# Hybrid decoder layer on one core: router logits in four column groups, shared expert's up projection in eight parts

## The chip, the core and the metric

The kernel runs on one core of a Trainium2 chip. The core has TensorE (PE, matmuls), VectorE (DVE), ScalarE (ACT), GpSimd (POOL) and SyncE (SP, which here issues most of the DMAs). Each engine runs its own instruction list in order; the lists are tied together by semaphores, which one engine raises and another waits on. Matmuls read SBUF and write PSUM, which has eight banks of 512 fp32 columns on 128 partitions.

The metric is the time of one execution in microseconds (us), the median of several runs. Traces come from one profiled execution.

## What is computed

One layer: an input LayerNorm, three parallel token mixers (convolution, gated recurrence, sparse attention) with gates, an output projection, a second LayerNorm, then a mixture of experts, and a last LayerNorm. The change lies in the first part of the mixture of experts, for 256 tokens of width 1024:

```python
def moe(x, router_w, router_b, w_gu, w_dn, ws_gu, ws_dn):
    ...
        scores = jax.nn.sigmoid((xb @ router_w).astype(jnp.float32))      # 32 experts
        _, sel = lax.top_k(scores + router_b.astype(jnp.float32), TOPK_EXPERTS)   # 4 of them
        w = jnp.take_along_axis(scores, sel, axis=-1)
        w = w / jnp.sum(w, axis=-1, keepdims=True) * ROUTE_SCALE
        ...
        a_s, u_s = jnp.split(xb @ ws_gu, 2, axis=-1)                      # shared expert, 256 hidden
        return routed + (jax.nn.silu(a_s) * u_s) @ ws_dn
```

## The kernel before

The order on every engine is written out by hand; there is no scheduler. The 256 tokens are two blocks (b = 0, 1) of 128. A matmul of fp32 data is recorded as two passes, each with its weight load, so 8 matmuls give 16 passes.

**Up to the change.** The output projection (`tokm`, L1157) makes four products of 512 columns: two halves of block 0, then two of block 1. DVE adds each to the residual `h` (L1005) and takes statistics, then normalises the block (`layer_norm`, L730 to L745, with one small power on POOL). PE transposes the normalised block (`transpose_h`, L1143) into PSUM, eight tiles of 128x128. ACT and DVE copy it into `hT` (L509, L511, L1012), which the matmuls of router and shared expert read. ACT also rounds `h` to `h_high` (L665), and DVE puts the remainder `h - h_high` in the place of `h` as `h_low` (L1017), which later feed the gather.

**Around the change**, PE's list is: transposes of block 0 (they stand in the midst of the output projection); a quarter of the shared expert's up projection (`shared_up(0, 0)`); transposes of block 1; router logits; `shared_up(1, 0)`; two small transposes of the scores; `shared_up(0, 1)`; the ranks of the selected tokens within their expert (L1397 to L1401); `shared_up(1, 1)`; gather. In `shared_up(g, b)`, g = 0 is the half that goes through silu, g = 1 the half that multiplies it, b the token block, and each call has two feature blocks f of eight matmuls. The products lie in banks 0 and 1, which most of the kernel's earlier products share in turns: `start_turn` waits until a bank has been emptied, and `s_turn` counts finished turns. SP, too, waits on that counter before it overwrites a weight slot.

The router's logits are formed with experts on 32 partitions and tokens on 256 columns: `feat` (L1149) accumulates eight matmuls over the model width, with 32 columns of router weights `rw` as the stationary side. ACT takes their sigmoid (L667), PE turns the scores to token-major form (L1392), DVE copies them (L1022), adds the bias, finds the top four and forms `sel` (L1023 to L1031), then gates. After the ranks, DVE forms the one-hot matrices (`find_slots`, L1047) that the gather multiplies with, and the hidden values `hid_s` of the shared expert (L1060).

**After it.** The gather (L1413) picks each expert's tokens; the shared expert's down projection (L1471) starts the sums in banks 4 to 7; then 16 expert pairs follow, each with up (L1449), down (L1464) and add (L1434). The weights of each pair are loaded by SP into nine slots, as slots come free.

Other lines that are named: L1185 is an early product in two groups of 64 output partitions (`lo` is 0 or 64), each with its own 64 columns of weights:

```python
                for lo in (0, 64):
                    ins = T.matmul(banks(0)[lo:lo + 64, 0:SEQ], wI[:, k, NH_I + 3 * P:N_IDX_COLS], hT[:, k, :],
                                   start=(k == 0), stop=(k == KD - 1))
```

Of the kernel before, what the change touches and what calls it, by code (L numbers as in the profile page):

```python
# [68 lines left out]
def build(nc, x, ln_in_g, ln_in_b, w_in, b_in, conv_dw, conv_b, conv_ln_g, conv_ln_b, w_conv_proj,  # L69
# [7 lines left out]
    with ctx:  # L77
# [3 lines left out]
        def sem(name):  # L81
            return ctx.enter_context(nc.semaphore(name))
# [101 lines left out]
        xT = area(2208, 3, KD, 2 * CAP)  # L184
        hid = area(5280, F_E)
        silu_e = area(5536, F_E)
        scores_T = silu_e
        at = EXTRA + 3 * SLOT
        rw = area(at, KD, NE)
        h_high = exact_area("h_high", at + 256, TB, D)  # L190
# [10 lines left out]
        wsum = area(at + 624, TB)  # L201
        cmax = area(at + 626, 1)
        slot_info = area(at + 628, 2, 2)
        assert at + 632 <= POOL_F
        hidT = consts[:, 3:5, :].rearrange("p a t -> p (a t)")
        iota_t = consts[:, 5:7, :].rearrange("p a t -> p (a t)")
        count = sb("count", [1, 1], I32)
# [3 lines left out]
        def banks(a, n=1):  # L211
            return ps[:, a:a + n, :].rearrange("p b n -> p (b n)")
# [32 lines left out]
        s_mg = sem("merged_ready"); s_rs = sem("mix_residual_ready")  # L245
        s_gb2 = sem("ln_mix_params_loaded"); s_gb3 = sem("ln_ffn_params_loaded")
        s_h2 = sem("h2_ready"); s_h2Tp = sem("h2T_in_psum"); s_h2T = [sem("h2T_block0_ready"), sem("h2T_block1_ready")]
        s_ro = sem("router_loaded"); s_rl = sem("router_logits_ready"); s_rsg = sem("router_scores_ready"); s_rst = sem("router_scores_token_major")
        s_sel = sem("selection_ready"); s_rk = sem("ranks_ready"); s_cnt = sem("count_ready")
        s_hh = sem("h2_high_ready"); s_hl = sem("h2_low_ready"); s_hr = sem("h2_restored")  # L250
        s_ssl = sem("shared_silu_ready"); s_sh = sem("shared_hidden_ready"); s_sdn = sem("shared_down_ready")
# [245 lines left out]
        def _(act):  # L497
# [7 lines left out]
            def hT_out(ready, done, b):  # L505

                act.wait_ge(ready, b + 1)
                if b == 0:
                    nc.scalar.copy(hT[:, :, 0:P], banks(2, 2).rearrange("p (k t) -> p k t", k=KD)).then_inc(done[0], 1)  # L509
                else:  # L510
                    nc.scalar.copy(hT[:, 0:4, P:SEQ], banks(4).rearrange("p (k t) -> p k t", k=4)).then_inc(done[1], 1)  # L511
# [148 lines left out]
                branch_gate(2, m)  # L660


            for b in range(TB):
                hT_out(s_h2Tp, s_h2T, b)
                nc.scalar.copy(h_high[:, b, :], h[:, b, :]).then_inc(s_hh, 1)  # L665
            act.wait_ge(s_rl, 1)
            nc.scalar.activation(scores_T[0:NE, :], banks(2)[0:NE, 0:SEQ], ACT.Sigmoid).then_inc(s_rsg, 1)  # L667
            act.wait_ge(s_turn, T_SH + 1)
            nc.scalar.activation(silu_s.rearrange("p f t -> p (f t)"), banks(T_SH % 2), ACT.Silu).then_inc(s_ssl, 1)
            act.wait_ge(s_ssl, 1)  # L670
            act.sem_inc(s_free[T_SH % 2], 1)

            def take_xT(n):
                act.wait_ge(s_xp, n + 1)
# [29 lines left out]
        def _(dve):  # L704
# [10 lines left out]
            def link(ins):  # L715
                step(ins)
                sync()
# [278 lines left out]
                merge(2, m)  # L996


            for b in range(TB):
                for half in range(2):  # L1000
                    n = 2 * b + half
                    t = T_OUT + n
                    dve.wait_ge(s_turn, t + 1)
                    hh = h[:, b, half * 512:(half + 1) * 512]
                    V.scalar_tensor_tensor(hh, hh, 2 * ALPHA, banks(t % 2), ALU.mult, ALU.add).then_inc(s_rs, 1)  # L1005
                    dve.wait_ge(s_rs, n + 1)
                    dve.sem_inc(s_free[t % 2], 1)
                    step(V.bn_stats(stats[:, 2 * b + half, :], hh))

                layer_norm(h[:, b, :], b, s_h2, eps=4 * EPS, stats_done=True, gb_ready=((s_gb2, 32), (s_gb2, 32)))  # L1010
            dve.wait_ge(s_h2Tp, 2)
            V.tensor_copy(hT[:, 4:8, P:SEQ], banks(5).rearrange("p (k t) -> p k t", k=4)).then_inc(s_h2T[1], 1)  # L1012


            for b in range(TB):
                dve.wait_ge(s_hh, b + 1)
                V.tensor_tensor(h_low[:, b, :], h[:, b, :], h_high[:, b, :].bitcast(F32), ALU.subtract).then_inc(s_hl, 1)  # L1017

            dve.wait_ge(s_rst, 1)
            dve.wait_ge(s_ro, 32)  # L1020
            dve.wait_ge(q_g, 6)
            link(V.tensor_copy(scores.rearrange("p b e -> p (b e)"), banks(4)[:, 0:2 * NE]))  # L1022
            link(V.tensor_tensor(biased, scores, rb.rearrange("p (o e) -> p o e", o=1).to_broadcast((P, TB, NE)), ALU.add))  # L1023
            for b in range(TB):
                step(V.max(top8[:, b, :], biased[:, b, :]))
# [18 lines left out]
            def find_slots(g):  # L1044
                full = (P, 4, CAP)
                for b in range(TB):
# [10 lines left out]

            dve.wait_ge(s_ssl, 1)
            dve.wait_ge(s_turn, T_SH + 2)
            V.tensor_tensor(hid_s.rearrange("p f t -> p (f t)"), silu_s.rearrange("p f t -> p (f t)"), banks((T_SH + 1) % 2),  # L1060
                            ALU.mult).then_inc(s_sh, 1)

            link(V.tensor_scalar(g_over, rank_in, float(CAP), None, ALU.is_ge))
# [66 lines left out]
        def _(pe):  # L1130
# [3 lines left out]
            def start_turn(t):  # L1134
                if turns_on[t % 2]:
                    pe.wait_ge(s_free[t % 2], turns_on[t % 2])
                turns_on[t % 2] += 1
# [8 lines left out]
            def feat(dst, w, c0, m=P, src=hT, nk=KD):  # L1146

                for k in range(nk):
                    ins = T.matmul(dst, w[:, k, c0:c0 + m], src[:, k, :], start=(k == 0), stop=(k == nk - 1))  # L1149
                return ins  # L1150
# [214 lines left out]

            def shared_up(g, b):
                t = T_SH + g
                if b == 0:  # L1370
                    start_turn(t)
                w = slot(I_SGU, KD, 512)
                for f in range(2):
                    for k in range(KD):
                        ins = T.matmul(banks(t % 2)[:, f * SEQ + b * P:f * SEQ + (b + 1) * P],  # L1375
                                       w[:, k, (2 * g + f) * P:(2 * g + f + 1) * P], hT[:, k, b * P:(b + 1) * P],
                                       start=(k == 0), stop=(k == KD - 1))
                if b == 1:
                    ins.then_inc(s_turn, 1)

            arrived(pe, I_SGU)
            pe.wait_ge(s_h2T[0], 1)
            shared_up(0, 0)
            transpose_h(s_h2, s_h2Tp, 1)

            pe.wait_ge(s_ro, 32)
            pe.wait_ge(s_h2T[1], 2)
            feat(banks(2)[0:NE, 0:SEQ], rw, 0, m=NE).then_inc(s_rl, 1)
            shared_up(1, 0)
            pe.wait_ge(s_rsg, 1)  # L1390
            for b in range(TB):
                ins = T.transpose(banks(4)[:, b * NE:(b + 1) * NE], scores_T[0:NE, b * P:(b + 1) * P], consts[0:NE, 0, 0:NE])  # L1392
            ins.then_inc(s_rst, 1)
            shared_up(0, 1)

            pe.wait_ge(s_sel, 1)
            T.matmul(banks(3)[:, 0:NE], before, sel[:, 0, :], start=True, stop=True)  # L1397
# [2 lines left out]
            for b in range(TB):  # L1400
                ins = T.matmul(banks(3)[:, 64:64 + NE], ones, sel[:, b, :], start=(b == 0), stop=(b == 1))  # L1401
            ins.then_inc(s_rk, 1)
            shared_up(1, 1)

            def gather(n):

# [10 lines left out]
            def find_slot_info(p):  # L1417
                g = p // 2
                pe.wait_ge(s_oh, g + 1)
                for b in range(TB):  # L1420
                    for e in range(2):
                        c = (2 * (p % 2) + e) * CAP
                        ins = T.matmul(banks(2)[e * CAP:(e + 1) * CAP, 0:2], one_hot[g % 2][:, b, c:c + CAP].bitcast(F32),  # L1423
                                       gate_tok[:, b, 2 * p + e, :], start=(b == 0), stop=(b == 1))
                ins.then_inc(s_gt, 1)
# [46 lines left out]
                                       w_sdn[:, f, half * 512:(half + 1) * 512], start=(f == 0), stop=False)  # L1472
                return ins

            pe.wait_ge(s_sh, 1)
            pe.wait_ge(s_hl, TB)
            gather(0)
            find_slot_info(0)
            arrived(pe, I_SDN)
            w_sdn = slot(I_SDN, 2, D)  # L1480
            shared_down(0)
# [80 lines left out]
```

## Time and profile before

| | us |
|---|---|
| median of 3 runs (636.04 to 637.18) | 637.04 |
| the profiled execution | 635.36 |
| its span, first to last instruction | 633.6 |
| PE busy in the span | 596.4 (94%) |
| PE weight loads (beside the matmuls) | 402.6 (64%) |
| DVE busy | 265.0 (42%) |
| ACT busy | 116.1 (18%) |
| POOL busy | 25.7 (4%) |

How to read it: busy time is a share of the whole span and says little of a single stretch. The chain of waits follows the last instruction backwards, at each step to what released it; a piece of that chain is time that counts. The timeline lists instructions in order of time; in square brackets stands how long the engine had been idle before, and what ended that. The end of a matmul is modelled, so a group's duration includes the tail of its last pass. The slices are 40 equal parts of the span, 15.84 us each.

### The profile page before, as it was taken

What the parts mean: (1) busy time and instruction counts of PE and PEld (TensorE: products, weight loads), DVE (VectorE), ACT (ScalarE), POOL (GpSimd) and SP (SyncE); (2) the same over time, 40 slices, a digit from 0 to 9 for tenths busy, and PEclk for the clock granted to TensorE, in tenths of its full rate; (3) what the DMA queues carried; (4) which work ended last, traced back from release to release, by engine and by line L of the source; (5) the groups of instructions that cost most, each with busy time, mean ns of one, the idle gap of its engine ahead of it and who ended that gap; (6) DMA issues with size and microseconds to landing.
All of it is one profiled execution on the core that took longest, in us unless ns stands there. A gap on an engine that the chain in (4) does not pass through costs nothing.

```text
span 633.6 us, 7281 instructions
## 1 busy us (share of the span) xinstructions
PE 596.4 (94%) x3047; PEld 402.6 (64%) x3047; DVE 265.0 (42%) x524; ACT 116.1 (18%) x221; POOL 25.7 (4%) x37
## 2 busy tenths in 40 slices
PE   1999999999999999999999999999999999999990
PEld 0888888856799998888845854444455444444330
DVE  4305899779798932311133422121212122111226
ACT  0311111752312220000001301111111111111110
POOL 5010000000000001000000000000000000000001
PEclk9999999999999999999999999999999999999996
DMA  8994745132300059376097148999999999999611
GB/s 285 388 381 173 271 177 185 47 145 107 133 1 1 1 190 340 118 267 222 13 389 284 45 141 334 395 394 393 395 394 393 394 394 393 394 393 394 251 55 67
DMA packets 64965, 154.23 MB, mean 243 GB/s; under 512 B 1614, under 2 KB 2756, under 8 KB 64932
## 3 DMA queue, kind: packets, MB, share of 16 engines
q1 hardware_dynamic: 62868, 147.11, 62.7%
q0 software_dynamic: 1488, 4.62, 2.2%
q10 hardware_dynamic: 576, 2.03, 1.0%
q8 instruction: 25, 0.41, 0.3%
q14 instruction: 8, 0.07, 0.0%
HBM read 152.69 MB, written 1.06 MB: 243 GB/s over the span
## 4 chain that ended last, share of the span: by engine, by line
PE 88%; DVE 5%; ACT 3%; DMA 2%; issue 1%; POOL 0%; POOLq 0%; ACTq 0%; DVEq 0%
PE ps L1149 35%; PE ps L1449 17%; PE ps L1464 9%; PE ps L1413 5%; PE ps L1157 5%; PE ps L1434 5%; PE ps L1288 2%; DMA consts<-in_c_f 2%; PE ps L1375 2%; PE ps L1471 1%; PE ps L1261 1%; PE ps L1143 1%; PE ps L1423 1%; ACT pool L582 1%; PE ps L1494 1%
## 5 line engine op out<-in xcount | busy, mean ns | idle before, releaser
L1149 PE MATMUL ps<-hT,ring 128*128 128x256 f32 x864 | 192.0, 380 | 0.3 <-DVEq L889 0.3
L1149 PEld LDWEIGHTS ps<-hT,ring 128*128 128x128 f32 x864 | 163.0, 190 | 23.6 <-issue 2.2
L1449 PE MATMUL ps<-ring,pool 128*64 128x512 f32 x320 | 70.4, 592 | 0.0
L1097 DVE TENSOR_TENSOR y_low<-ps,y_high 128x512 fp32r<-128x512 f32 x32 | 22.1, 692 | 78.4 <-ACT y_high L690 78.4
L1449 PEld LDWEIGHTS ps<-ring,pool 128*64 128x64 f32 x320 | 23.5, 137 | 45.2 <-issue 45.2
L1082 DVE SCALAR_TENSOR_TENSOR pool<-pool,ps 128x256 f32<-128x256 f32 x16 | 7.7, 480 | 99.8 <-ACT pool L683 99.8
L837 DVE SCALAR_TENSOR_TENSOR pool<-pool 128x256 f32<-128x256 f32 x120 | 47.8, 475 | 0.3
L1149 PE MATMUL ps<-pool,ring 128*128 128x256 f32 x192 | 45.4, 379 | 0.0
L1449 PE MATMUL ps<-pool 128*64 128x512 f32 x192 | 42.3, 593 | 0.0
L1149 PEld LDWEIGHTS ps<-pool,ring 128*128 128x128 f32 x192 | 36.5, 190 | 5.0
L1464 PE MATMUL ps<-ring,consts 128*64 128x512 f32 x160 | 36.5, 598 | 0.0
L940 DVE SCALAR_TENSOR_TENSOR pool<-pool,ps 128x256 f32<-128x256 f32 x16 | 6.7, 421 | 67.9 <-ACT pool L636 67.9
L1413 PE MATMUL ps<-one_hot,h_high 128*128 128x256 f32 x128 | 32.6, 294 | 0.8 <-DVE pool L1060 0.8
L690 ACT CAST y_high<-ps 128x512 fp32r<-128x512 f32 x32 | 18.8, 586 | 74.5 <-PE ps L1464 74.5
L1413 PEld LDWEIGHTS ps<-one_hot,h_high 128*128 128x128 f32 x128 | 24.0, 188 | 12.6 <-issue 11.6
L1449 PEld LDWEIGHTS ps<-pool 128*64 128x64 f32 x192 | 13.7, 137 | 27.6 <-issue 27.6
L1413 PE MATMUL ps<-one_hot,h_low 128*128 128x256 f32 x128 | 30.7, 279 | 0.0
L1157 PE MATMUL ps<-ring,pool 128*128 128x512 f32 x64 | 27.8, 592 | 0.0
L1434 PE MATMUL ps<-y_high,token_of 128*128 128x512 f32 x64 | 27.0, 421 | 0.3 <-DVE y_low L1097 0.3
L636 ACT ACTIVATE pool<-ps,params 128x256 f32<-128x256 f32 x24 | 11.3, 469 | 80.1 <-PE ps L1149 80.1
L1434 PE MATMUL ps<-y_low,token_of 128*128 128x512 f32 x64 | 25.3, 396 | 0.0
L683 ACT ACTIVATE pool<-ps 128x256 f32<-128x256 f32 x16 | 6.2, 385 | 104.1 <-PE ps L1449 104.1
(238 smaller groups left out, 603.5 us busy)
## 6 DMA issues: line engine op xcount, KB each, us to landing
ring<-in_w_expert_gu SPq DMA_DIRECT2D x20, 2048.0 KB, 17.9
ring<-in_w_in SPq DMA_DIRECT2D x14, 2048.0 KB, 13.1
pool<-in_w_expert_gu SPq DMA_DIRECT2D x12, 2048.0 KB, 17.4
ring<-in_w_expert_dn SPq DMA_DIRECT2D x10, 2048.0 KB, 17.3
pool<-in_w_expert_dn SPq DMA_DIRECT2D x6, 2048.0 KB, 17.3
ring<-in_w_out SPq DMA_DIRECT2D x2, 2048.0 KB, 14.1
ring<-in_w_att_proj SPq DMA_DIRECT2D x1, 2048.0 KB, 7.6
ring<-in_w_conv_proj SPq DMA_DIRECT2D x1, 2048.0 KB, 7.7
```

The source lines that it names most:

```text
L636: nc.scalar.activation(gate_tmp[:, n % 2, :], banks(t % 2)[:, 0:SEQ], ACT.Tanh, scale=0.5, bias=col(B_GATE + 8 * BRANCH[br][0] + m)).then_ ...
L690: nc.scalar.copy(y_high[:, half * 512:(half + 1) * 512], banks(half)).then_inc(s_yh, 1)
L837: ins = V.scalar_tensor_tensor(conv[:, c, :], src, dw[:, c, k:k + 1], conv[:, c, :], ALU.mult, ALU.add)
L1097: V.tensor_tensor(y_low[:, half * 512:(half + 1) * 512], banks(half), y_high[:, half * 512:(half + 1) * 512].bitcast(F32), ALU.subtract).t ...
L1149: ins = T.matmul(dst, w[:, k, c0:c0 + m], src[:, k, :], start=(k == 0), stop=(k == nk - 1))
L1157: ins = T.matmul(dst, src[:, k, b * P:(b + 1) * P], w[:, k, c0:c0 + n], start=(k == 0), stop=(k == nk - 1))
L1288: ins = T.matmul(banks(bk, 2)[:, m * P:(m + 1) * P], Y[:, m * P:(m + 1) * P], X[:, m * P:(m + 1) * P], start=True, stop=True)
L1375: ins = T.matmul(banks(t % 2)[:, f * SEQ + b * P:f * SEQ + (b + 1) * P], w[:, k, (2 * g + f) * P:(2 * g + f + 1) * P], hT[:, k, b * P:(b + ...
L1413: ins = T.matmul(banks(0, 2)[:, k * SEQ:(k + 1) * SEQ], part_[:, b, c], one_hot[g % 2][:, b, :], start=(b == 0 and m == 0), stop=(b == 1 a ...
L1434: ins = T.matmul(banks(4 + 2 * b + half), token_of[p % 2][:, b * P:(b + 1) * P], part_[:, half * 512:(half + 1) * 512], start=False, stop= ...
L1449: ins = T.matmul(banks(2)[e * CAP:(e + 1) * CAP, :], xT[:, p % 3, k, e * CAP:(e + 1) * CAP], w[:, k, :], start=(k == 0), stop=(k == KD - 1))
L1464: ins = T.matmul(banks(half)[e * CAP:(e + 1) * CAP, :], hidT[:, f * P + e * CAP:f * P + (e + 1) * CAP], w[:, e, f, half * 512:(half + 1) * ...
```

## The change

The router's eight matmuls are spread over four groups of 32 PSUM partitions: matmul k writes group k % 4, so each group sums two of the eight. DVE copies the 128x256 result out as `logit_parts`. Two further matmuls, one for each token block, take `logit_parts` as the stationary side and a 128x32 matrix `fold` as the moving side, which has a one wherever the row's number modulo 32 is the column's. That sums the four parts and gives logits with tokens on partitions at once. ACT takes the sigmoid from PSUM. `fold` is added up on DVE from four 32-column blocks of the identity.

The shared expert's up projection is called in eight parts (g, b, f) in another order: all of block 0 ahead of the transposes of block 1, then one part after the router, two after the fold, one after the ranks. Its products go to banks 6 and 7, without `start_turn`. The wait for `hid_s` moves from ahead of the gather to ahead of the shared down projection. ACT casts block 1 to `h_high` before it copies block 1 of `hT`; DVE takes the subtraction of block 0 ahead of its copy of block 1.

```diff
@@ scalar
-            for b in range(TB):
-                hT_out(s_h2Tp, s_h2T, b)
+            hT_out(s_h2Tp, s_h2T, 0)
+            for b in range(TB):
+                act.wait_ge(s_h2, b + 1)
                 nc.scalar.copy(h_high[:, b, :], h[:, b, :]).then_inc(s_hh, 1)
-            act.wait_ge(s_rl, 1)
-            nc.scalar.activation(scores_T[0:NE, :], banks(2)[0:NE, 0:SEQ], ACT.Sigmoid).then_inc(s_rsg, 1)
+            hT_out(s_h2Tp, s_h2T, 1)
+            act.wait_ge(s_rst, 1)
+            nc.scalar.activation(scores.rearrange("p b e -> p (b e)"), banks(1)[:, 0:TB * NE], ACT.Sigmoid).then_inc(s_rsg, 1)
             act.wait_ge(s_turn, T_SH + 1)
-            nc.scalar.activation(silu_s.rearrange("p f t -> p (f t)"), banks(T_SH % 2), ACT.Silu).then_inc(s_ssl, 1)
-            act.wait_ge(s_ssl, 1)
-            act.sem_inc(s_free[T_SH % 2], 1)
+            nc.scalar.activation(silu_s.rearrange("p f t -> p (f t)"), banks(6), ACT.Silu).then_inc(s_ssl, 1)
@@ vector
+            link(V.tensor_tensor(fold, ident[:, 0:NE], ident[:, NE:2 * NE], ALU.add))
+            link(V.tensor_tensor(fold, fold, ident[:, 2 * NE:3 * NE], ALU.add))
+            step(V.tensor_tensor(fold, fold, ident[:, 3 * NE:4 * NE], ALU.add))
             for b in range(TB):
                 for half in range(2):
...
-            dve.wait_ge(s_h2Tp, 2)
-            V.tensor_copy(hT[:, 4:8, P:SEQ], banks(5).rearrange("p (k t) -> p k t", k=4)).then_inc(s_h2T[1], 1)
-
-
-            for b in range(TB):
+            for b in range(TB):
+                dve.wait_ge(s_h2Tp, b + 1)
+                if b == 1:
+                    V.tensor_copy(hT[:, 4:8, P:SEQ], banks(5).rearrange("p (k t) -> p k t", k=4)).then_inc(s_h2T[1], 1)
                 dve.wait_ge(s_hh, b + 1)
                 V.tensor_tensor(h_low[:, b, :], h[:, b, :], h_high[:, b, :].bitcast(F32), ALU.subtract).then_inc(s_hl, 1)
 
-            dve.wait_ge(s_rst, 1)
+            dve.wait_ge(s_rl, 1)
+            V.tensor_copy(logit_parts, banks(2)[:, 0:SEQ]).then_inc(s_rc, 1)
             dve.wait_ge(s_ro, 32)
             dve.wait_ge(q_g, 6)
-            link(V.tensor_copy(scores.rearrange("p b e -> p (b e)"), banks(4)[:, 0:2 * NE]))
+            dve.wait_ge(s_rsg, 1)
...
-            V.tensor_tensor(hid_s.rearrange("p f t -> p (f t)"), silu_s.rearrange("p f t -> p (f t)"), banks((T_SH + 1) % 2),
+            V.tensor_tensor(hid_s.rearrange("p f t -> p (f t)"), silu_s.rearrange("p f t -> p (f t)"), banks(7),
                             ALU.mult).then_inc(s_sh, 1)
@@ tensor
-            def shared_up(g, b):
-                t = T_SH + g
-                if b == 0:
-                    start_turn(t)
+            def shared_up(g, b, f):
                 w = slot(I_SGU, KD, 512)
-                for f in range(2):
-                    for k in range(KD):
-                        ins = T.matmul(banks(t % 2)[:, f * SEQ + b * P:f * SEQ + (b + 1) * P],
-                                       w[:, k, (2 * g + f) * P:(2 * g + f + 1) * P], hT[:, k, b * P:(b + 1) * P],
-                                       start=(k == 0), stop=(k == KD - 1))
-                if b == 1:
+                for k in range(KD):
+                    ins = T.matmul(banks(6 + g)[:, f * SEQ + b * P:f * SEQ + (b + 1) * P],
+                                   w[:, k, (2 * g + f) * P:(2 * g + f + 1) * P], hT[:, k, b * P:(b + 1) * P],
+                                   start=(k == 0), stop=(k == KD - 1))
+                if b == 1 and f == 1:
                     ins.then_inc(s_turn, 1)
 
             arrived(pe, I_SGU)
             pe.wait_ge(s_h2T[0], 1)
-            shared_up(0, 0)
+            for g in range(2):
+                for f in range(2):
+                    shared_up(g, 0, f)
             transpose_h(s_h2, s_h2Tp, 1)
 
             pe.wait_ge(s_ro, 32)
             pe.wait_ge(s_h2T[1], 2)
-            feat(banks(2)[0:NE, 0:SEQ], rw, 0, m=NE).then_inc(s_rl, 1)
-            shared_up(1, 0)
-            pe.wait_ge(s_rsg, 1)
-            for b in range(TB):
-                ins = T.transpose(banks(4)[:, b * NE:(b + 1) * NE], scores_T[0:NE, b * P:(b + 1) * P], consts[0:NE, 0, 0:NE])
+            for k in range(KD):
+                lo = NE * (k % 4)
+                ins = T.matmul(banks(2)[lo:lo + NE, 0:SEQ], rw[:, k, :], hT[:, k, :], start=(k < 4), stop=(k >= 4))
+            ins.then_inc(s_rl, 1)
+            shared_up(0, 1, 0)
+            pe.wait_ge(s_rc, 1)
+            for b in range(TB):
+                ins = T.matmul(banks(1)[:, b * NE:(b + 1) * NE], logit_parts[:, b * P:(b + 1) * P], fold, start=True, stop=True)
             ins.then_inc(s_rst, 1)
-            shared_up(0, 1)
+            shared_up(0, 1, 1)
+            shared_up(1, 1, 0)
 
             pe.wait_ge(s_sel, 1)
...
             ins.then_inc(s_rk, 1)
-            shared_up(1, 1)
+            shared_up(1, 1, 1)
...
-            pe.wait_ge(s_sh, 1)
             pe.wait_ge(s_hl, TB)
             gather(0)
             find_slot_info(0)
+            pe.wait_ge(s_sh, 1)
             arrived(pe, I_SDN)
```

## Rows read from the trace of the kernel before

**Rows 1.** The page: GB/s in 40 slices, and the chain's shares by engine.

```profile
GB/s 285 388 381 173 271 177 185 47 145 107 133 1 1 1 190 340 118 267 222 13 389 284 45 141 334 395 394 393 395 394 393 394 394 393 394 393 394 251 55 67
...
PE 88%; DVE 5%; ACT 3%; DMA 2%; issue 1%; POOL 0%; POOLq 0%; ACTq 0%; DVEq 0%
```

**Rows 2.** Chain of waits, 347 to 369 and 613: start us, us, what.

```profile
347.93 1.11 PE ps L1143 x8
...
349.05 0.70 DVE hT L1012
...
349.89 3.61 PE ps L1149 x16
353.50 3.77 PE ps L1375 x32
357.27 0.23 PE ps L1392 x2
357.51 3.77 PE ps L1375 x32
...
361.87 0.45 PE ps L1401 x4
362.31 3.67 PE ps L1375 x32
...
366.07 0.70 DVE pool L1060
...
366.82 2.13 PE ps L1413 x16
...
613.05 3.61 PE ps L1464 x16
```

**Rows 3.** Timeline, PE, 342 to 367: start us, us, operation, [idle before <- releaser].

```profile
342.70 3.73 PE L1375 MATMUL ps<-hT,ring 128*128 128x128 f32 x32
...
347.93 1.09 PE L1143 MATMUL ps<-consts,h 128*128 128x128 f32 x8 [1.49 <-DVE h L745]
...
349.89 3.61 PE L1149 MATMUL ps<-hT,pool 128*32 128x256 f32 x16 [0.87 <-DVE hT L1012]
...
366.82 0.38 PE L1413 MATMUL ps<-one_hot,h_high 128*128 128x256 f32 x1 [0.85 <-DVE pool L1060]
```

**Rows 4.** PE at L1185 (timeline) and the router (L1149: durations min/median/max, ns; timeline).

```profile
30.34 3.67 PE L1185 MATMUL ps<-hT,ring 128*64 128x256 f32 x32
...
30.34 0.65 PE L1185 MATMUL ps<-hT,ring 128*64 128x256 f32 x4
...
L1149 PEld LDWEIGHTS ps<-hT,pool x16: 106/110/110, 349.9 to 352.9; 128*32 128x32 f32 x16
L1149 PE MATMUL ps<-hT,pool x16: 376/379/379, 349.9 to 353.1; 128*32 128x256 f32 x16
...
352.69 0.81 PE L1149 MATMUL ps<-hT,pool 128*32 128x256 f32 x3
```

**Rows 5.** Timeline, DVE and ACT, 321 to 364.

```profile
321.43 0.69 DVE L1005 SCALAR_TENSOR_TENSOR h<-h,ps 128x512 f32<-128x512 f32 x1 [5.37 <-PE ps L1157]
...
349.66 2.35 DVE L1017 TENSOR_TENSOR h_low<-h,h_high 128x1024 fp32r<-128x1024 f32 x2
...
350.60 1.28 ACT L667 ACT_TABLE_LOAD   x1
...
353.54 0.37 ACT L667 ACTIVATE pool<-ps 32x256 f32<-32x256 f32 x1 [1.66 <-PE ps L1149]
...
357.80 0.23 DVE L1023 TENSOR_TENSOR pool<-pool 128x64 f32<-128x64 f32 x1
...
358.97 0.19 DVE L1031 TENSOR_SCALAR pool<-pool 128x64 f32<-128x64 f32 x1
...
363.03 0.76 DVE L1047 TENSOR_TENSOR one_hot<-pool 128x256 fp32r<-128x256 f32 x2
```

**Rows 6.** Windows: stretch: us, busy of PE, PEld, DVE, ACT, POOL, granted clock, DMA, GB/s.

```profile
343.00:350.00 7.00, 4.64 (x40) 4.24 (x40) 5.07 (x8) 0.95 (x2) 1.53 (x1) 1.00 0.82 289
```

More of the change, by code:

```diff
@@ L186, in build @@
         silu_e = area(5536, F_E)
-        scores_T = silu_e
+        logit_parts = silu_e
         at = EXTRA + 3 * SLOT
@@ L203, in build @@
         slot_info = area(at + 628, 2, 2)
-        assert at + 632 <= POOL_F
+        fold = area(at + 632, NE)
+        assert at + 664 <= POOL_F
         hidT = consts[:, 3:5, :].rearrange("p a t -> p (a t)")
@@ L247, in build @@
         s_h2 = sem("h2_ready"); s_h2Tp = sem("h2T_in_psum"); s_h2T = [sem("h2T_block0_ready"), sem("h2T_block1_ready")]
-        s_ro = sem("router_loaded"); s_rl = sem("router_logits_ready"); s_rsg = sem("router_scores_ready"); s_rst = sem("router_scores_token_major")
+        s_ro = sem("router_loaded"); s_rl = sem("router_logit_parts_in_psum"); s_rc = sem("router_logit_parts_ready"); s_rst = sem("router_logits_token_major"); s_rsg = sem("router_scores_ready")
         s_sel = sem("selection_ready"); s_rk = sem("ranks_ready"); s_cnt = sem("count_ready")
```

## Prediction

> **What bounds the kernel now.** I read the page's chain first: TensorE (PE) holds 88% of the chain that ended last, so a saving counts where PE itself stands still or does less work [rows 1]. The change touches only the stretch between the output projection and the first gather, so I then read the chain there, piece by piece. It is PE nearly throughout, broken by three waits [rows 2, 3]. PE ends the first quarter of the shared expert's up matmuls at 342.70 + 3.73 = 346.43 and stands 1.49 us until VectorE (DVE) has normalised token block 1. After the transposes of that block it stands 0.87 us until the copy out of PSUM is done. At the end it stands 0.85 us until DVE has formed the shared expert's hidden values (L1060), ahead of the gather. Between these lie the router's 3.61 us, two small transposes of 0.23 us, and three more quarters of 3.67 to 3.77 us [rows 2].
>
> Two more views say what lies beside. ScalarE (ACT) and DVE are mostly waiting for PE in this stretch [rows 5]. From the gather on, everything is released by PE, so what PE gains here moves the rest of the kernel forward as a block, unless the weight stream stops it (third rival).
>
> **The change part by part.**
>
> *Shared expert's order.* The 128 passes on L1375 (64 matmuls of two passes) stay, in eight parts of 16 passes, about 1.88 us each. All four parts of block 0 now come before the transposes of block 1: 342.70 + 3.73 + 3.77 gives 350.2 for their end. The normalised block is there at 347.9 (its transposes began at 347.93) [rows 2], so the wait of 1.49 us is gone. The 3.77 us that covers it is taken from after the router, not added. The transposes come 2.3 us later, which by itself is only reordering. Gain 1.49 us; were block 1 later by more than 2.3 us, the rest of the wait would return.
>
> The 0.87 us wait for the copy stays: the transposes still stand right ahead of the router with nothing between, and the copies on ACT and DVE are unchanged. What is moved past them costs nothing. ACT's cast of block 1 (1.05 us) now precedes its copy, but can run from 347.9 to 349.0 while PE works until 350.2. DVE's first subtraction (half of the 2.35 us) fits there too, and the second runs under the router and the following part [rows 5].
>
> *Router logits.* Before: 8 matmuls, 16 passes with 32 columns of weights and 256 moving columns, one after the other, 3.61 us or 0.226 us a pass [rows 2]. After: the same 16 passes, on four groups of 32 columns. The trace has no four groups. The nearest row is L1185 with two groups of 64: 32 passes over the same 256 moving columns in 3.67 us, 0.115 us each, so two groups run fully side by side [rows 4]. The bounds are 3.61 us (no overlap) and a quarter, 0.90 us. I take 0.95 us: four rounds, with starts a little apart, since two groups lose nothing against one. Gain 2.66 us, from 0 to 2.71.
>
> The doubling at L1185 is exact. The Trainium skill ("TensorE: Matmul & The Clock Gate", Measured speedup vs the span model) reports 2.38 times for three column tiles and 3.07 for four row tiles. By an estimate with 3.07 the router would take 1.18 us and the whole would come out 0.23 us higher; this kernel's own two-group row loses less than that.
>
> *Logits out, fold, scores.* DVE copies the 128x256 logit parts from PSUM. That lies between 0.23 us (its 64-wide operation) and 0.70 us (512 wide, L1012) [rows 2, 5]; about 0.4, because it is linear in between. It is covered by the part of 1.88 us that PE runs meanwhile, even after DVE's second subtraction. If it were not, PE would wait with everything queued behind it. The folding matmuls replace the two transposes: two matmuls of two passes with 128 columns of weights and 32 moving columns. That shape is on L1401: four passes, 0.45 us, against 0.23 us [rows 2]. Loss 0.22 us.
>
> The sigmoid moves behind the fold and takes the place of DVE's copy. ACT's sigmoid of 32x256 took 0.37 us; for 128x64 I allow 0.2 to 0.6. Its table load (1.28 us) was done ahead of the wait in the old order and stands behind the hT copy in the new one, some 3.5 us before the fold ends [rows 5]. From the biased sum to the selection DVE takes 359.16 - 357.80 = 1.36 us [rows 5], so the selection stands about 1.9 us after the fold, while PE has 3.77 us of shared parts to run. Free, with some 1.9 us of cover. The second table load falls between sigmoid and silu, while the part that silu needs is still running.
>
> *Ranks and the gather.* Before, the gather waited for the hidden values behind a whole quarter. Now it waits for the one-hot matrix alone. That one was ready at 363.79, 1.48 us after the ranks' end at 362.31 [rows 2, 5]; PE now has one eighth, 1.84 us, to run, which leaves 0.36 us. The hidden values are wanted only by the shared down matmuls, after gather and slot info (2.1 us and more), and take 0.75 us (366.07 to 366.82) [rows 2]. The wait of 0.84 us between shared matmuls and gather goes. What is late next is the one-hot: were it late by more than the 0.36 us, PE would wait for the excess.
>
> *The rest.* Three additions of 32 columns on DVE build the fold matrix, at most 0.23 us each by the 64-wide sum; they stand where DVE waits 5.37 us for the output projection [rows 5]. Dropped waits for free banks were not holding PE (its only idle times are the three above). SP's turn counter moves with PE; the one expert load that hangs on it starts some 0.8 us later in relation to the first expert pair. The weight stream has 17 us to spare (below). Cost 0.
>
> **The sum.** -1.49 - 2.66 + 0.22 - 0.84 = -4.77 us. The profiled execution took 635.36 us (span 633.6 and 1.8 around it): 630.6 for it. It lies 1.7 us under the median of 637.04, within 0.7 of the fastest run; the difference carries over to the median: 632.3 us.
>
> **The rivals.**
>
> *The groups overlap less.* If PE starts the passes strictly in program order and the two passes of a matmul follow each other, the second pass of a group holds back the next group, and no more than two run at once: nine slots of 0.226 us, 2.03 us, and 633.4 us in all. The first four passes on L1185 take 0.65 us together, where three serial ones take 0.81 [rows 4]: two slots, not the three that this order would need. That speaks against it, though it shows two groups only. The Trainium skill (the same page, What overlaps and what doesn't) says that matmuls start and end in strict order; by that rule this rival holds unless the passes of neighbouring groups alternate. No overlap at all, so that the change doesn't do what it says, gives 3.61 us and 634.9.
>
> *A late one-hot.* It has the smallest cover, 0.36 us. An additional 0.9 us on DVE's path from ranks to one-hot would cost 0.5: 632.8.
>
> *The weight stream takes it back.* It runs at 394 GB/s without a pause until the 38th slice [rows 1]. That slice has 251 of 394, so the stream ends near 586.1 + 0.64 x 15.84 = 596.2, while the last down matmuls start at 613.05 [rows 2]. With 17 us of lead, and the stream released by the same PE events, it can't bind after a shift of 5. If it did: 637, no change.
>
> *Slower: each change of column group drains the array.* Then no weight load and no fill would lie under another pass, and each of the 16 passes would cost its full 0.379 + 0.110 us [rows 4]: 7.8 us in place of 3.61, 4.2 more, against 2.11 gained elsewhere: 639.1. The point from which the change loses is a router of 3.61 + 2.11 = 5.7 us, 0.36 us a pass. L1185 changes group from pass to pass at 0.115 us each, which speaks against it. The Trainium skill ("TensorEngine Tiling (Array Packing)", Key Properties) has a change of the tiling mode, not of the tile, drain the engine; that is met once on entering and once on leaving the block, as with the 32-column block of before.
>
> TensorE's clock I leave at its full level: the granted clock is 1.00 even in the stretch with two of the waits [rows 6], and these shrink.
>
> **How the numbers follow.** Forecast 0.72; two groups at once 0.11; no overlap 0.05; late one-hot 0.05; given back 0.03; drained 0.04. About 0.2% (1.3 us) is what a measurement of this kernel can tell from no change. Faster: 0.72 + 0.11 + 0.05 + 0.05 = 0.93; within 0.2%: 0.03; slower: 0.04. The range runs from 631.2 (the forecast less the 1.0 us by which the runs before reach below their median) to 634.0 (two groups at once, and half of that 1.0). Outside stay no overlap, given back and drained, 0.12.
>
> **What would show it.** After: 64 L1375-like passes in a row from 342.7, no idle before the block 1 transposes; the router's 16 passes in about 1 us; an unchanged wait of 0.87 before them; no idle before ranks and before the gather, which starts near 362.1 instead of 366.82; an expert loop of the same length. A router block of 2 us, a wait before the gather, or a longer expert loop would each name the step that failed.

## The result and the profile after

The changed kernel took 630.75 us, the median of 4 executions (630.13 to 631.33). The kernel before, measured beside it, took 636.54 (635.19 to 637.18). The ratio is 0.9914 with a 95% interval of 0.9902 to 0.9925: 5.5 us less, between 4.8 and 6.2. The forecast was 632.3 with a range down to 631.2, so the time lies 0.45 us below the range. In two later sets of executions the ratio was 0.9907 (0.9892 to 0.9923) and 0.9911 (0.9894 to 0.9927).

The chain of waits after, over the stretch of [rows 2]:

```profile
344.07 7.14 PE ps L1375 x64
351.22 0.89 PE ps L1147 x8
...
352.13 0.70 DVE hT L1018
...
352.96 1.07 PE ps L1392 x16
354.04 1.98 PE ps L1375 x16
356.02 0.37 PE ps L1397 x4
356.38 3.65 PE ps L1375 x32
...
361.07 1.87 PE ps L1375 x16
362.94 1.88 PE ps L1419 x16
```

DVE's normalisation and the hidden values have left the chain; of the three breaks only the copy into `hT` stays. The timeline of PE and DVE beside it, to be held against [rows 3, 5]:

```profile
343.91 7.31 PE L1375 MATMUL ps<-hT,ring 128*128 128x128 f32 x64
351.05 1.04 PE L1147 MATMUL ps<-consts,h 128*128 128x128 f32 x8
...
352.96 1.07 PE L1392 MATMUL ps<-hT,pool 128*32 128x256 f32 x16 [0.88 <-DVE hT L1018]
353.97 2.05 PE L1375 MATMUL ps<-hT,ring 128*128 128x128 f32 x16
...
354.09 0.42 DVE L1023 COPY pool<-ps 128x256 f32<-128x256 f32 x1
...
355.85 0.53 PE L1397 MATMUL ps<-pool 128*128 128x32 f32 x4
356.22 3.82 PE L1375 MATMUL ps<-hT,ring 128*128 128x128 f32 x32
...
357.94 0.20 DVE L1035 TENSOR_SCALAR pool<-pool 128x64 f32<-128x64 f32 x1
...
361.44 0.76 DVE L1051 TENSOR_TENSOR one_hot<-pool 128x256 fp32r<-128x256 f32 x2
...
362.70 0.37 PE L1419 MATMUL ps<-one_hot,h_high 128*128 128x256 f32 x1
363.05 0.69 DVE L1064 TENSOR_TENSOR pool<-pool,ps 128x512 f32<-128x512 f32 x1 [0.58 <-PE ps L1375]
```

A time **by starts** is the distance from the start of one row to the start of the next; it leaves the modelled ends out. One measure serves for all comparisons below: the **stretch** from the start of the first shared matmul to the start of the first gather matmul. It was 366.82 - 342.70 = 24.12 us [rows 3] and is 362.70 - 343.91 = 18.79: 5.33 us less. Behind it nothing changed. From the first gather matmul to the last expert pair's down matmuls it is 613.05 - 366.82 = 246.23 before [rows 2], and 608.92 - 362.70 = 246.22 after:

```profile
608.92 3.61 PE ps L1470 x16
```

Ahead of it the profiled execution after came 1.21 us later (343.91 against 342.70), which is why its span is only 4.2 us shorter (629.4 against 633.6). That offset arises in the first 25 us, where the change does not reach; the third experiment deals with it.

### The profile page after: what moved, and what is told of

It is laid out like the page before. It is cut to its first block, busy times and chain, and to the rows that moved or that the text cites. A ratio compares the mean times of both kernels' runs of the same rounds, so it can differ in the third digit from the quotient of the medians.

```text
span 629.4 us, 7289 instructions
## 1 busy us (share of the span) xinstructions
PE 594.5 (94%) x3049; PEld 402.6 (64%) x3049; DVE 265.6 (42%) x527; ACT 116.0 (18%) x221; POOL 25.7 (4%) x37
## 4 chain that ended last, share of the span: by engine, by line
PE 89%; DVE 5%; ACT 3%; DMA 2%; issue 1%; POOLq 0%; POOL 0%; ACTq 0%; DVEq 0%
PE ps L1153 34%; PE ps L1455 17%; PE ps L1470 9%; PE ps L1419 5%; PE ps L1161 5%; PE ps L1440 5%; PE ps L1375 2%; PE ps L1292 2%; DMA consts<-in_c_f 2%; PE ps L1477 1%; PE ps L1265 1%; PE ps L1147 1%; PE ps L1429 1%; ACT pool L583 1%; PE ps L1500 1%
## 5 line engine op out<-in xcount | busy, mean ns | idle before, releaser
L691 ACT CAST y_high<-ps 128x512 fp32r<-128x512 f32 x32 | 18.8, 586 | 74.5 <-PE ps L1470 74.5
```

Of the source, the lines that this page charges most:

```text
L691: nc.scalar.copy(y_high[:, half * 512:(half + 1) * 512], banks(half)).then_inc(s_yh, 1)
```

## The experiments

**Each half of the change alone.** First the new order with the old router:

```diff
-            for k in range(KD):
-                lo = NE * (k % 4)
-                ins = T.matmul(banks(2)[lo:lo + NE, 0:SEQ], rw[:, k, :], hT[:, k, :], start=(k < 4), stop=(k >= 4))
-            ins.then_inc(s_rl, 1)
+            feat(banks(2)[0:NE, 0:SEQ], rw, 0, m=NE).then_inc(s_rl, 1)
             shared_up(0, 1, 0)
-            pe.wait_ge(s_rc, 1)
+            pe.wait_ge(s_rsg, 1)
...
```

> The new order, eight parts, banks 6 and 7 and the moved wait, but the router's old serial logits and the two small transposes. Measure: the stretch from the first shared matmul to the first gather matmul, by starts, which is 24.12 us before and 18.79 after. Theory A (the two changes add up, and a wait is worth what separates the starts of the passes around it, tail of the last pass and seams included): the router puts 2.53 us back and the fold 0.13 the other way, so 21.2 us, 2.9 us less than before. Theory B (the waits are worth the idle time read off the trace, 1.49 + 0.84, and the rest of the gain belongs to the router or to other places): 21.8 us. The whole kernel: 2.9 against 2.3 us under before.

Then the new router in the old order:

```diff
-            feat(banks(2)[0:NE, 0:SEQ], rw, 0, m=NE).then_inc(s_rl, 1)
+            for k in range(KD):
+                lo = NE * (k % 4)
+                ins = T.matmul(banks(2)[lo:lo + NE, 0:SEQ], rw[:, k, :], hT[:, k, :], start=(k < 4), stop=(k >= 4))
+            ins.then_inc(s_rl, 1)
             shared_up(1, 0)
-            pe.wait_ge(s_rsg, 1)
+            pe.wait_ge(s_rc, 1)
...
```

> Four column groups and the folding matmul alone, in the old order of quarters in banks 0 and 1 with the gather's old wait. Theory A: the stretch is 24.12 - 2.53 + 0.13 = 21.7 us and the kernel about 2.4 us under before; both old waits are there in full. Theory B (the router's gain is larger than its block shows, because something behind it also gets shorter): under 21.3 us.

The timeline of PE with the new order alone:

```profile
343.84 7.31 PE L1374 MATMUL ps<-hT,ring 128*128 128x128 f32 x64
...
352.90 3.61 PE L1152 MATMUL ps<-hT,pool 128*32 128x256 f32 x16 [0.88 <-DVE hT L1018]
356.44 2.05 PE L1374 MATMUL ps<-hT,ring 128*128 128x128 f32 x16
358.42 0.30 PE L1393 MATMUL ps<-consts,pool 32*128 32x32 f32 x2
358.66 3.84 PE L1374 MATMUL ps<-hT,ring 128*128 128x128 f32 x32
...
365.15 0.37 PE L1415 MATMUL ps<-one_hot,h_high 128*128 128x256 f32 x1
```

and with the new router alone:

```profile
343.99 3.73 PE L1380 MATMUL ps<-hT,ring 128*128 128x128 f32 x32
349.21 1.09 PE L1148 MATMUL ps<-consts,h 128*128 128x128 f32 x8 [1.48 <-DVE h L746]
351.18 1.07 PE L1395 MATMUL ps<-hT,pool 128*32 128x256 f32 x16 [0.88 <-DVE hT L1016]
352.18 3.84 PE L1380 MATMUL ps<-hT,ring 128*128 128x128 f32 x32
...
365.57 0.39 PE L1421 MATMUL ps<-one_hot,h_high 128*128 128x256 f32 x1 [0.85 <-DVE pool L1065]
```

Stretches of 21.31 and 21.58 us: 2.81 us from the order, 2.54 from the router, 5.35 together against 5.33 measured for both. The halves add up, so neither hides or helps the other. Theory A (21.2 and 21.7) is 0.1 off in each; theory B (21.8, and under 21.3) is out in both. The whole kernel agrees: ratios 0.9958 (0.9944 to 0.9972) and 0.9967 (0.9954 to 0.9979), beside a kernel before of 636.06. My terms were 2.33 for the order and 2.66 - 0.22 = 2.44 for the router, so most of what the sum lacked, 0.48 us, lies in the order.

The router's 2.54 us is more than its two blocks show. By starts the logits fell from 3.54 to 1.01 us, and the fold takes 0.37 us where the two small transposes took 0.24: 2.40 in all. But the part of 16 passes ahead of the small transposes takes 1.98 us (356.44 to 358.42), and ahead of the fold 1.88 (353.97 to 355.85). Those 0.10 us, most of the difference, went with the transposes, so the fold costs about 0.03 us net.

**What a wait is worth.** Each of the two removed waits was put back by itself. For the hidden values:

```diff
+            pe.wait_ge(s_sh, 1)
             pe.wait_ge(s_hl, TB)
             gather(0)
             find_slot_info(0)
-            pe.wait_ge(s_sh, 1)
```

> The changed kernel with one edit: the wait for the shared hidden values stands ahead of the gather again. Theory A (a wait costs the distance of starts): DVE's product starts 0.35 us after the first gather matmul started without the wait, takes 0.69 and hands over in 0.06, so the stretch grows by 1.1 us to 19.9. Theory B (it costs the 0.84 us of idle time): 19.6. Rival: nothing, if the one-hot matrix is what releases the gather: 18.8.

```profile
342.78 7.31 PE L1375 MATMUL ps<-hT,ring 128*128 128x128 f32 x64
...
362.66 0.39 PE L1419 MATMUL ps<-one_hot,h_high 128*128 128x256 f32 x1 [0.85 <-DVE pool L1064]
```

The stretch is 19.88 us, 1.09 more, as theory A has it (19.9), although the row in brackets says 0.85, as it did in [rows 3]. For block 1:

```diff
-            for g in range(2):
-                for f in range(2):
-                    shared_up(g, 0, f)
+            shared_up(0, 0, 0)
+            shared_up(0, 0, 1)
             transpose_h(s_h2, s_h2Tp, 1)
...
+            shared_up(1, 0, 0)
+            shared_up(1, 0, 1)
             shared_up(0, 1, 0)
```

> The changed kernel with only two parts of block 0 ahead of the transposes of block 1 and the other two behind the router, as before the change. Theory A (a wait is worth the distance of starts: 5.23 us from the first shared pass to the transposes, less 3.57 us of passes): the stretch grows by 1.66 us to 20.45. Theory B (the idle time of the trace, 1.49 us): 20.28.

This one gave 364.61 - 342.52 = 22.09 us, 3.30 more, which neither theory has. The windows (busy time of PE, PEld, DVE, ACT, POOL, then granted clock, DMA share, GB/s) show why:

```profile
346.00:350.00 4.00, 1.64 (x19) 1.18 (x21) 3.56 (x4) 2.17 (x3) 0.28 (x1) 1.00 0.98 364
350.00:354.00 4.00, 4.00 (x31) 3.13 (x24) 1.11 (x2) 0.75 (x1) 0.00 (x0) 0.57 0.07 24
```

Behind the two waits, in whose window PE was busy for 1.64 of 4 us, the granted clock fell from 2.4 to 1.2 GHz for most of the next window, and the passes there slowed down. So the price held two things, and the run was made again:

> The kernel with the old wait for block 1 once more. If the fall of the granted clock belongs to this order of work, the stretch is 22.1 us again; if it depends on where the execution stands when the waits come, it can be 20.4 us with a clock of 1.00 throughout, which would also be the price of the wait alone.

```profile
343.43 3.73 PE L1375 MATMUL ps<-hT,ring 128*128 128x128 f32 x32
348.64 1.09 PE L1147 MATMUL ps<-consts,h 128*128 128x128 f32 x8 [1.48 <-DVE h L746]
350.61 1.07 PE L1391 MATMUL ps<-hT,pool 128*32 128x256 f32 x16 [0.88 <-DVE hT L1018]
351.61 5.62 PE L1375 MATMUL ps<-hT,ring 128*128 128x128 f32 x48
```

```profile
346.00:350.00 4.00, 2.26 (x19) 1.83 (x17) 3.43 (x4) 1.27 (x2) 1.20 (x1) 1.00 1.00 378
350.00:354.00 4.00, 3.39 (x37) 2.89 (x38) 2.02 (x3) 1.64 (x2) 0.00 (x0) 1.00 0.28 105
```

The same program kept its clock this time: 363.92 - 343.43 = 20.49 us, 1.70 more than the changed kernel (theory A: 20.45). The wait alone is worth 1.70 us where the row says 1.48. The fall cost another 22.09 - 20.49 = 1.60 us. What PE did in the waits does not tell the two executions apart. These are the 4 us that begin 3.57 us after the first shared matmul, in the run that fell and in the one that did not:

```profile
346.09:350.09 4.00, 1.64 (x18) 1.20 (x20) 3.65 (x4) 2.26 (x3) 0.20 (x1) 1.00 0.96 358
347.00:351.00 4.00, 1.65 (x18) 1.20 (x20) 3.65 (x4) 2.26 (x3) 0.20 (x1) 1.00 1.00 381
```

Why one execution fell and the other did not stays open.

Together 1.70 + 1.09 = 2.79 us, which is what the new order gained (2.81). Why a wait is worth some 0.2 us more than its idle time can be read off the starts. The idle time is counted from the modelled end of the last pass, which is 0.275 us long; without the wait the next pass starts 0.03 us (gather) or 0.11 us (transposes) after that pass *started*. That is 0.24 us for the gather's wait. For block 1 it is 0.16, and the transposes behind the wait took 0.06 us more to the router (1.97 by starts against 1.91).

**Does the kernel before lose its clock there too?** It has the same two waits, so its median could have held falls that its profile doesn't show.

> The kernel before, one more profile. Theory A (its stretch is 24.1 us in every execution; the extra gain is only the mis-sized waits): 24.1 us, granted clock 1.00 from 22 to 610 us. Theory B (in some executions PE's clock falls for a while behind the two waits of 1.49 and 0.87 us, as in the kernel with the old wait): a stretch of some 25.8 us and a granted clock near 0.57 in the window from 350 to 354 us. One profile without a fall leaves B open, one with it shows it.

> As the run before it: 24.1 us by theory A; by theory B either 24.1 or about 25.8 us with a lower granted clock behind the waits.

> As the two runs before it: 24.1 us by theory A; by theory B either 24.1 or about 25.8 us with a lower granted clock behind the waits.

The stretches are 24.12, 24.12 and 24.11 us with a granted clock of 1.00 there. None of four profiles shows a fall. That it is needed for the gain is ruled out, since 24.1 - 18.8 holds without it. That it never happens in the kernel before isn't shown, and one number hints that it does: in the set with the ratio of 0.9907, the slowest of nine executions (637.29 us) had a mean granted clock of 0.988, as had the run with the fall, where the other eight had 0.990 to 0.992. The mean counts the end of the span too, where PE has nothing left to do, and no profile of that execution exists, so it stays a hint.

These profiles, with the first one, settle the offset ahead of the stretch. The first shared matmul starts at 342.70, 343.71, 343.96 and 342.97 us, and from there to the end of the span it is 290.86 to 290.87 us in all four. What differs lies in the first 25 us. The window from 19 to 22 us of the last two:

```profile
19.00:22.00 3.00, 3.00 (x15) 3.00 (x14) 1.25 (x5) 1.74 (x4) 0.00 (x0) 1.00 1.05 386
19.00:22.00 3.00, 3.00 (x24) 3.00 (x23) 1.39 (x6) 1.75 (x4) 0.00 (x0) 1.00 1.05 388
```

PE runs 15 passes in 3 us in one execution and 24 in the other, and becomes quick later in the first. The column of the granted clock reads 1.00 in both, but only because a stretch without a record counts as full speed. The trace's first clock record, of full speed, begins at 19.57, 21.21, 21.98 and 20.08 us in the four profiles, and the later it begins, the later the first shared matmul. In the third profile the passes double from 6 to 11 in a microsecond at 22 us, in the fourth from 7 to 11 at 20 us, where the record begins. So the offset goes with the clock; that the level ahead of the record is 1.2 GHz is inferred from the slow passes. This was tried from the other side, on top of the version below: 20 matmuls on constant data, which DVE writes first, while PE waits for its first loads.

```diff
+            pe.wait_ge(s_warm, 1)
+            for i in range(20):
+                T.matmul(banks(5)[:, 0:SEQ], r1[:, 0:P], r1[:, 0:SEQ], start=True, stop=True)
             pe.wait_ge(s_par, 16 * 10)
```

> The version with three parts, transposes, one part, and ahead of the kernel's first work 20 matmuls on constant data into a bank that nothing uses yet, while PE waits 14 us for the first loads. They add nothing to the result. Theory A (single executions differ by about 1 us because the passes between 14 and 20 to 22 us take twice their later time, and the moment at which they become quick wanders by some 2 us): with PE busy earlier those passes are quick from the start, the first matmul of the shared expert comes up to 2.7 us earlier, the stretch stays 17.8 us, and the executions lie closer together. Theory B (the first us are bound by loads, and the spread comes from them): nothing earlier, the same spread of about 1 us. A loss is possible if the extra matmuls run past 14 us.

```profile
1.20 11.90 PE L1168 MATMUL ps<-pool 128*128 128x256 f32 x40 [1.20 <-DVE pool L748]
...
15.58 1.97 PE L1148 MATMUL ps<-consts,h 128*128 128x128 f32 x16
17.97 3.87 PE L1162 MATMUL ps<-ring,hT 128*128 128x132 f32 x32 [0.43 <-DMA ring<-in_w_in]
```

The clock record begins at 7.31 us here. The 16 transposes take 1.97 us in place of 3.47 to 3.67 and the first shared matmul starts at 341.39, 1.3 us or more ahead of every profile of the kernel before. A wait for the first weights (0.43 us) appears and takes part of the gain. The median was 628.79 us, ratio 0.9884 (0.9864 to 0.9904). But the executions did not move closer together (627.75 to 630.72): the first part of theory A held, the second did not. Their mean granted clocks go the same way, 0.991 for the two at 627.8, 0.989 for the two at 628.8 and 0.987 for the one at 630.72, so the clock still differs among them; where in the kernel, no row shows.

**Groups and program order.** Two variants of the router block. With two groups, copy and fold use 64 partitions:

```diff
-                lo = NE * (k % 4)
-                ins = T.matmul(banks(2)[lo:lo + NE, 0:SEQ], rw[:, k, :], hT[:, k, :], start=(k < 4), stop=(k >= 4))
+                lo = NE * (k % 2)
+                ins = T.matmul(banks(2)[lo:lo + NE, 0:SEQ], rw[:, k, :], hT[:, k, :], start=(k < 2), stop=(k >= 6))
...
```

> The changed kernel with the router's eight matmuls on two column groups of 32 in place of four; logit parts and fold matrix then use 64 partitions. Theory A (groups run side by side, a matmul's two passes one after the other, 0.215 us a slot): eight slots, so the router's block grows by 0.86 us from 1.01 to 1.87 by starts, and the stretch to 19.65. Rival (the block is bound by something else than the number of groups): about 1.0 us as with four.

```diff
-                lo = NE * (k % 4)
-                ins = T.matmul(banks(2)[lo:lo + NE, 0:SEQ], rw[:, k, :], hT[:, k, :], start=(k < 4), stop=(k >= 4))
+                lo = NE * (k // 2)
+                ins = T.matmul(banks(2)[lo:lo + NE, 0:SEQ], rw[:, k, :], hT[:, k, :], start=(k % 2 == 0), stop=(k % 2 == 1))
```

> The changed kernel with the eight matmuls issued group by group: matmuls 0 and 1 to group 0, 2 and 3 to group 1, and so on, so four passes of a group stand together in the program. Theory A (each group takes up its own passes, whatever stands between them in the program): four slots of 0.215 us again, the block 1.0 us, stretch 18.8. Theory B (passes start in program order, so that the passes of one group hold back the next group): 13 slots, 2.9 us, stretch 20.7.

PE's timeline with two groups:

```profile
352.36 1.92 PE L1392 MATMUL ps<-hT,pool 128*32 128x256 f32 x16 [0.88 <-DVE hT L1018]
354.21 2.05 PE L1375 MATMUL ps<-hT,ring 128*128 128x128 f32 x16
356.19 0.63 PE L1397 MATMUL ps<-pool 64*128 64x32 f32 x4
356.75 3.84 PE L1375 MATMUL ps<-hT,ring 128*128 128x128 f32 x32
```

and with four groups, issued group by group:

```profile
352.60 1.09 PE L1392 MATMUL ps<-hT,pool 128*32 128x256 f32 x16 [0.87 <-DVE hT L1018]
353.62 2.05 PE L1375 MATMUL ps<-hT,ring 128*128 128x128 f32 x16
```

By starts the block takes 1.85 us with two groups and 1.02 group by group, against 1.01 in the changed kernel. The number of groups sets the time, and of the two orders tried in the program neither changes it. The stretch with two groups was 363.25 - 343.31 = 19.94, 0.3 above theory A: the fold over 64 partitions took 0.56 us by starts (356.19 to 356.75) in place of 0.37, and the part ahead of it 1.98 in place of 1.88. Group by group it was 362.36 - 343.54 = 18.82, as theory A has it.

**The wait that was left.** The 0.88 us for the copy into `hT` can be covered with work that is there:

```diff
-            for g in range(2):
-                for f in range(2):
-                    shared_up(g, 0, f)
+            shared_up(0, 0, 0)
+            shared_up(0, 0, 1)
+            shared_up(1, 0, 0)
             transpose_h(s_h2, s_h2Tp, 1)
+            shared_up(1, 0, 1)
```

> The changed kernel with three parts of block 0 ahead of the transposes of block 1 and the fourth behind them, where PE waits 0.88 us for the copy out of PSUM. Theory A (that wait is still on the path, and a part of 1.88 us covers it): the three parts end about 0.15 us after block 1 is normalised, so no new wait arises; stretch 17.9 us, kernel 0.9 us under the changed one. Rival (the wait moves: block 1 is not ready, or the copies run late beside the matmuls, and the time only changes place): 18.6 to 18.9 us, no difference.

```profile
342.97 5.52 PE L1375 MATMUL ps<-hT,ring 128*128 128x128 f32 x48
348.33 1.04 PE L1147 MATMUL ps<-consts,h 128*128 128x128 f32 x8
349.20 1.95 PE L1375 MATMUL ps<-hT,ring 128*128 128x128 f32 x16
351.08 1.07 PE L1393 MATMUL ps<-hT,pool 128*32 128x256 f32 x16
```

No idle time is left on PE in the stretch, which falls to 360.82 - 342.97 = 17.85 us. The ratio to the kernel before was 0.9903 (0.9886 to 0.9919). Side by side with the changed kernel on another chip:

> The changed kernel on the same chip as the next run, for a comparison side by side. Stretch 18.79 us, 5.3 us under the kernel before.

> Three parts of block 0, the transposes of block 1, then the fourth part, once more, beside the changed kernel on the same chip. The stretch is 17.84 against 18.79 us in the traces; if nothing else differs its executions lie 0.95 us (0.15%) under those of the changed kernel. If the gain is given back elsewhere: no difference in the median.

Again 17.84 against 18.79 in the traces; the medians were 630.18 and 630.53, ratios 0.9905 (0.9888 to 0.9921) and 0.9911 (0.9894 to 0.9927). The 0.95 us stand in both pairs of traces; the executions, 0.35 us apart with a spread of over 1 us, do not tell theory A from its rival. With the early matmuls on top it has the lowest median of all versions, though the intervals of the ratios overlap. Another set of executions of the changed kernel itself:

> The changed kernel once more, beside kernels that build on it, to set its gain on one chip. Theory A (the stretch is 18.79 us in place of 24.11, and nothing else changes): 5.3 us under the kernel before, ratio 0.9916. Theory B (my sum of 4.77 us was right and the first measurement's extra came from where the runs before lay): ratio 0.9925.

It gave 0.9907 (0.9892 to 0.9923): theory A's 0.9916 lies in the interval, B's 0.9925 just outside it. In the other two sets 0.9925 lies on or inside the edge, so it is the traces that decide for 5.33 us.

## Why the prediction was right or wrong

**The way it went** was as forecast: the two waits gone, the router on four groups, the fold, and everything behind moved forward as a block. Three terms were right in size: the router block (0.95 forecast; 1.01 by starts), the wait for the copy (unchanged, 0.88), the expert loop (unchanged). The fold cost 0.13 us by starts (0.37 against 0.24) where I had 0.22.

**The step that failed** is the size of the two waits: "Gain 1.49 us" in the shared expert's order, and "The wait of 0.84 us between shared matmuls and gather goes". Put back alone they cost 1.70 and 1.09 us, 0.46 more than my 2.33. I took the idle time from the rows, which begins at the modelled end of the last pass, and left out the tail of that pass, most of which an unbroken stream hides under the next. It also made me move the transposes by 2.3 us, where they moved by 1.91 by starts. Of the rest of the 0.56 us between 5.33 and 4.77, the fold's lower price is 0.09, and the 0.10 ahead of the small transposes I had at nothing; the router's gain was 0.12 under my 2.66.

**The second error is the anchor**, the measured time from which the sum is subtracted, in the step "the difference carries over to the median: 632.3 us". The median of three that I subtracted from, 637.04, was high: with one more execution it was 636.54, and in three further sets of the same kernel 636.06, 636.69 and 636.05. That is 0.4 to 1.0 us, and it made my lower end, 631.2, too high by itself. The profiled execution's 635.36 lay under all these, and I used it only for the size of the step. With the gain at 5.33 and the anchor at 636.54 the sum would have been 631.2, within the spread of the executions. The other 0.46 us of the 5.79 between the two medians no trace shows; it lies within the interval of 4.8 to 6.2. Either error mended alone would have put the lower end at 630.6 or 630.7, just under the measured 630.75.

**The covers** that I had named held. The copy of the logit parts took 0.42 us (about 0.4 forecast) and ended 1.3 us ahead of the fold. The selection was ready at 358.14, 1.7 us before the ranks (1.9 forecast). The one-hot was ready at 362.20, 0.5 us before the gather (0.36). The hidden values came during the gather and no row shows a wait for them.

**The rivals.** That two groups at once are the most, because passes start in program order, fell in the block of 1.01 us itself. The run issued group by group shows more: the four passes that stand together in the program for one group did not hold back the next. The Trainium skill has matmuls start and end strictly in order ("TensorE: Matmul & The Clock Gate", What overlaps and what doesn't). These traces do not agree for the passes of different column groups, taken in the kernel's order: 13 slots, 2.9 us, would have been needed, and it took 1.02. The measurement decides. Whether the engine takes up the groups independently or the passes are put in another order on the way to it can't be told from the rows. Draining at each change of group fell with it: 0.06 us a pass, not 0.49. The Trainium skill's speed-up for four row tiles, 3.07 (the same page, Measured speedup vs the span model), would have given 1.18 us by my estimate; the four column groups here gave 3.54 / 1.01 = 3.5. The one-hot was not late, and the weight stream took nothing back. The clock, which I left at its full level, kept it in this stretch in every profile of both kernels, but a kernel with the old wait for block 1, the wait for the copy and the new router lost it once.

## What to carry to other kernels

Value a wait on TensorE by the distance of the starts around it less the passes' own pitch, not by the idle time in the row: here that was 0.22 and 0.24 us more. Take the anchor for a forecast of under 1% from as many executions as there are, and let the range hold what the anchor can move. Spreading a small matmul with 32 output partitions over four column groups paid here although a folding matmul had to follow: 2.54 us net. And a granted clock of 1.00 is only as good as the record behind it: look at the pace of the passes too.

## What was not expected of the hardware

Four passes on four column groups start within 0.05 us of each other (352.60 to 352.65) also when the program lists all passes of one group ahead of the next. And behind two waits of 1.48 and 0.88 us with eight transposes between them the granted clock fell to 1.2 GHz in one of two executions of one program, at a cost of 1.60 us. Six other profiles with these two waits show no fall, and none of the ten without the longer one does. These are too few cases to say whether a kernel without it is spared that risk.
